# Expert weights of a hybrid block through a ring of eight 2 MB slots, gate/up in 4 MB transfers

### What is the reference?

```python
N_EXPERTS = 32; TOP_K = 4; D_EXPERT = D_MODEL = 1024; SEQ = 256

def clamped_swiglu(gu):
    gate, up = jnp.split(gu, 2, axis=-1)
    gate = jnp.minimum(gate, 7.0)
    up = jnp.clip(up, -7.0, 7.0)
    return gate * jax.nn.sigmoid(gate * 1.702) * (up + 1.0)

def moe_ffn(h, router_w, router_b, w_gu, b_gu, w_dn, b_dn):
    logits = h @ router_w + router_b
    top_v, top_e = lax.top_k(logits, TOP_K)
    gates = jax.nn.softmax(top_v, axis=-1)
    # for every expert e, over the tokens that chose it:
    #   y = clamped_swiglu(x @ w_gu[e] + b_gu[e]) @ w_dn[e] + b_dn[e]
    # out[token] += gate * y

x = x + moe_ffn(rms_norm(x, ffn_norm_g), router_w, router_b,
                w_gate_up, b_gate_up, w_down, b_down)
return rms_norm(x, final_norm_g)
```

### Which lines change?

The ring has eight slots; `spare` is no longer one. Gate/up weights come as 4 MB transfers over two neighbouring slots, four adjacent rows and 32 KB a partition; down weights stay at 2 MB. A pair is filled again once both of its halves are used. The normalised rows of the third norm are stored in the order in which weight rows lie on the partitions, so the gather and the router read them without a stride; the router weights and the gain are loaded in that order. (The passes for experts with more than 64 tokens are changed alike.)

```diff
-UNITS = 9
+UNITS = 8
...
     def gu_unit(e, q):
-        return a["w_gate_up"][e, 2 * P * q:2 * P * (q + 1), :].rearrange("(p k) n -> p k n", k=2)
+        return a["w_gate_up"][e, 4 * P * q:4 * P * (q + 1), :].rearrange("(p k) n -> p k n", k=4)
...
-    stream = []
+    stream, landed, fills = {}, {}, [0] * UNITS
     GU_AT, DN_AT = [0] * NE, [0] * NE
+    n_units = 0
     for e in range(NE + 1):
         if e < NE:
-            GU_AT[e] = len(stream)
-            stream += [gu_unit(e, q) for q in range(4)]
+            GU_AT[e] = n_units
+            for q in range(2):
+                stream[n_units] = (gu_unit(e, q), 2)
+                n_units += 2
         if e:
-            DN_AT[e - 1] = len(stream)
-            stream += [dn_unit(e - 1, j) for j in range(2)]
+            DN_AT[e - 1] = n_units
+            for j in range(2):
+                stream[n_units] = (dn_unit(e - 1, j), 1)
+                n_units += 1
+    for n in stream:
+        fills[n % UNITS] += 1
+        landed[n] = 16 * fills[n % UNITS]
...
-        units = [early[:, UW * i:UW * (i + 1)] for i in range(6)] + [rflat[:, UW * i:UW * (i + 1)] for i in range(2)] + [spare[:, :]]
-        assert len(units) == UNITS
+        def unit_buf(n, width):
+            i = n % UNITS
+            region, i = (early, i) if i < 6 else (rflat, i - 6)
+            return region[:, UW * i:UW * (i + width)]
...
             def unit(n):
-
+                src, width = stream[n]
                 if n >= UNITS:
-                    sp.wait_ge(s["unit_used"], n - UNITS + 1)
-                k = stream[n].shape[1]
-                sp.dma_start(units[n % UNITS].rearrange("p (k n) -> p k n", k=k), stream[n]).then_inc(unit_in[n % UNITS], 16)
+                    sp.wait_ge(s["unit_used"], n - UNITS + width)
+                sp.dma_start(unit_buf(n, width).rearrange("p (k n) -> p k n", k=4), src).then_inc(unit_in[n % UNITS], 16)
...
-                    for i in range(4):
+                    for i in (0, 2):
                         unit(i)
                 if n == DN_BEFORE:
-                    for i in range(4, 6):
-                        unit(i)
+                    unit(4)
...
-                    sp.dma_start(w_rt[:, :, :], a["router_w"].rearrange("(k p) n -> p k n", p=P)).then_inc(s["rt_in"], 16)
+                    sp.dma_start(w_rt[:, :, :].rearrange("p (q k) n -> p q k n", k=4), a["router_w"].rearrange("(q p k) n -> p q k n", p=P, k=4)).then_inc(s["rt_in"], 16)
...
             sp.wait_ge(s["proj_done"], N_END)
-            for n in range(6, 8):
-                unit(n)
-            sp.wait_ge(s["lg_mm"], 2)
-            for n in range(8, len(stream)):
-                unit(n)
+            for n in stream:
+                if n >= 6:
+                    unit(n)
...
-            def x_rows(k):
-                return slice(2 * P * (k // 2) + k % 2, 2 * P * (k // 2 + 1), 2)
...
-                        last = mm(PB[4 + k // 4][:, (k % 4) * P:(k % 4 + 1) * P], x3n[:, tt, x_rows(k)], Pg[:, tt, :, :].rearrange("p a b -> p (a b)"), tt == 0, tt == 1)
+                        last = mm(PB[4 + k // 4][:, (k % 4) * P:(k % 4 + 1) * P], x3n[:, tt, k * P:(k + 1) * P], Pg[:, tt, :, :].rearrange("p a b -> p (a b)"), tt == 0, tt == 1)
...
                 for q in range(4):
                     if q == 3 and e:
                         turn(e - 1)
-                    n = GU_AT[e] + q
-                    pe.wait_ge(unit_in[n % UNITS], 16 * (n // UNITS + 1))
-                    gu_unit_mm(units[n % UNITS], e, q).then_inc(s["unit_used"], 1)
+                    n = GU_AT[e] + q // 2 * 2
+                    if q % 2 == 0:
+                        pe.wait_ge(unit_in[n % UNITS], landed[n])
+                    gu_half_mm(unit_buf(n, 2), e, q).then_inc(s["unit_used"], 1)
...
             def scale_rows(n, t, src, dst):
                 dve.wait_ge(s["rinv_n"], 2 * n + t + 1)
-                ts(dst[:, t, :], src[:, t, :], stat[:, n, 2, t:t + 1], ALU.mult).then_inc(s["xn_n"], 1)
+                out, in_ = dst[:, t, :], src[:, t, :]
+                if n == 3:
+                    out, in_ = out.rearrange("p (q k m) -> p q m k", q=2, k=4), in_.rearrange("p (q m k) -> p q m k", q=2, k=4)
+                ts(out, in_, stat[:, n, 2, t:t + 1], ALU.mult).then_inc(s["xn_n"], 1)
...
-                gcol = {0: gain(0), 1: gain(2), 2: gain(1), 3: gain(3)}[n]
+                gcol = {0: gain(0), 1: gain(2), 2: gain(1), 3: gainF}[n]
```

More of the change, by code:

```diff
@@ L457, in _ @@
                         sp.wait_ge(s["x_done"], p * NE + e + 1)
-                        for q in range(4):
-                            w = a["w_gate_up"][bass.ds(e, 1), 2 * P * q:2 * P * (q + 1), :].rearrange("o (p k) n -> (o p) k n", k=2)
-                            sp.dma_start(units[q].rearrange("p (k n) -> p k n", k=2), w).then_inc(s["x_w"], 16)
+                        for q in range(2):
+                            w = a["w_gate_up"][bass.ds(e, 1), 4 * P * q:4 * P * (q + 1), :].rearrange("o (p k) n -> (o p) k n", k=4)
+                            sp.dma_start(unit_buf(2 * q, 2).rearrange("p (k n) -> p k n", k=4), w).then_inc(s["x_w"], 16)
                         for j in range(2):
                             w = a["w_down"][bass.ds(e, 1), 4 * P * j:4 * P * (j + 1), :].rearrange("o (p k) n -> (o p) k n", k=4)
-                            sp.dma_start(units[4 + j].rearrange("p (k n) -> p k n", k=4), w).then_inc(s["x_w"], 16)
+                            sp.dma_start(unit_buf(4 + j, 1).rearrange("p (k n) -> p k n", k=4), w).then_inc(s["x_w"], 16)
             for t in range(TT):
@@ L904, in gu_bias, with gu_half_mm @@
                     mm(PB[c // 2][64 * (c % 2):64 * (c % 2) + CAP, :], bselv[0:3 * NE, (e % 4) * CAP:(e % 4 + 1) * CAP], bspl[:, c * 512:(c + 1) * 512], True, False)
-            def gu_unit_mm(w, e, q):
+            def gu_half_mm(w, e, q):
                 for k in range(2 * q, 2 * q + 2):
                     for c in range(4):
-                        o = (k % 2) * 2 * D + c * 512
+                        o = (k % 4) * 2 * D + c * 512
                         last = mm(PB[c // 2][64 * (c % 2):64 * (c % 2) + CAP, :], xg[:, k, e % 2, :], w[:, o:o + 512], False, k == KT - 1)
@@ L970, in down @@
                     n = DN_AT[e] + j
-                    pe.wait_ge(unit_in[n % UNITS], 16 * (n // UNITS + 1))
-                    dn_unit_mm(units[n % UNITS], j).then_inc(s["unit_used"], 1)
+                    pe.wait_ge(unit_in[n % UNITS], landed[n])
+                    dn_unit_mm(unit_buf(n, 1), j).then_inc(s["unit_used"], 1)
             def scatter_mm(e, landed):
@@ L1012, in _ @@
                         n = 2 * i + e
-                        pe.wait_ge(s["x_w"], 96 * n + 96)
+                        pe.wait_ge(s["x_w"], 64 * n + 64)
                         gu_bias(e)
                         for q in range(4):
-                            last = gu_unit_mm(units[q], e, q)
+                            last = gu_half_mm(unit_buf(q // 2 * 2, 2), e, q)
                         last.then_inc(s["x_gu"], 1)
@@ L1022, in _ @@
                         for j in range(2):
-                            last = dn_unit_mm(units[4 + j], j)
+                            last = dn_unit_mm(unit_buf(4 + j, 1), j)
                         last.then_inc(s["x_y"], 1)
@@ L1047, in _ @@
             act.dma_start(w_bn[:, :, 2 * HEADS:], cols(w_in, C_NG, n=3 * HEADS)).then_inc(s["wba_in"], 16)
-            act.dma_start(gainF[:, :].rearrange("p (q k) -> p q k", k=2), a["ffn_norm_g"].rearrange("o (q p k) -> p (o q) k", p=P, k=2)).then_inc(s["gf_in"], 16)
+            act.dma_start(gainF[:, :].rearrange("p (q k) -> p q k", k=4), a["ffn_norm_g"].rearrange("o (q p k) -> p (o q) k", p=P, k=4)).then_inc(s["gf_in"], 16)
             for t in range(TT):
@@ L1610, in _ @@
             dve.memset(lwp[:, :, NE:], 3e38)
+            dve.wait_ge(s["gf_in"], 16)
             residual(N_XO, 1, 0)
```

### Where does the old version spend its time?

How to read it: one execution, slowest core, us unless ns; L and a number is a source line. 1 busy time by engine, 2 the same in 40 slices (tenths; PEclk the granted TensorE clock), 3 DMA queues, 4 the chain that set the end, 5 groups by cost and what they waited for, 6 DMA issues and landing times.

```text
span 1499.2 us, 16755 instructions
## 1 busy us (share of the span) xinstructions
PE 1392.5 (93%) x7108; PEld 773.2 (52%) x7108; DVE 432.3 (29%) x858; ACT 212.7 (14%) x441; POOL 70.0 (5%) x69
## 2 busy tenths in 40 slices
PE   8999999998889999999999998988998998989986
PEld 7887988877678774444343333332332332333322
DVE  3544760143331232222212212211221222122113
ACT  3114313222240120000000000000000000000001
POOL 1212100005200000000000000000000000000000
PEclk9999999999999999999999999999999999999998
DMA  7353333363126828999999999999999999999993
GB/s 244 116 159 94 113 120 106 106 219 127 40 82 249 313 89 353 429 428 429 428 428 430 428 429 429 430 427 429 429 429 428 430 429 428 429 428 429 430 429 161
DMA packets 91884, 470.53 MB, mean 314 GB/s; under 512 B 8187, under 2 KB 63828, under 8 KB 67236
## 3 DMA queue, kind: packets, MB, share of 16 engines
q1 hardware_dynamic: 88500, 468.02, 76.6%
q0 software_dynamic: 656, 1.27, 0.3%
q10 hardware_dynamic: 2656, 0.19, 0.1%
HBM read 468.39 MB, written 1.05 MB: 313 GB/s over the span
## 4 chain that ended last, share of the span: by engine, by line
PE 56%; DMA 35%; DVE 6%; ACT 2%; issue 1%; DVEq 0%; ACTq 0%; SPq 0%
PE psum L473 54%; DMA early<-in_w_gate_up 20%; DMA ring<-in_w_gate_up 8%; DMA early<-in_w_down 5%; DVE early L1329 2%; PE psum L477 2%; DVE mb L1454 1%; DMA spare<-in_w_in 1%; ACT big L1032 1%; DVE small L1555 1%; ACT early L1032 0%; DMA early<-in_mem 0%; DVE early L1335 0%; DVE small L1332 0%; DVE small L1329 0%
## 5 line engine op out<-in xcount | busy, mean ns | idle before, releaser
L473 PE MATMUL psum<-early,big 128*64 128x512 f32 (+1 forms) x2096 | 468.3, 591 | 39.6 <-DMA early<-in_w_down 19.8
L473 PEld LDWEIGHTS psum<-early,big 128*64 128x64 f32 (+1 forms) x2096 | 146.1, 138 | 324.8 <-issue 243.7
L473 PE MATMUL psum<-spare,ring 128*128 128x256 f32 x1088 | 249.6, 388 | 5.4 <-ACT early L1032 4.5
L473 PEld LDWEIGHTS psum<-spare,ring 128*128 128x128 f32 x1088 | 208.4, 194 | 37.7 <-ACT early L1032 4.9
L473 PE MATMUL psum<-ring,big 128*64 128x512 f32 (+1 forms) x864 | 194.7, 548 | 14.8 <-DMA ring<-in_w_gate_up 9.2
L1332 DVE TENSOR_SCALAR big<-psum 128x512 f32<-128x512 f32 x64 | 41.2, 686 | 479.4 <-PE psum L473 479.4
L1032 ACT ACTIVATE big<-psum 128x512 f32<-128x512 f32 x108 | 62.6, 596 | 776.2 <-PE psum L473 405.9
L1329 DVE TENSOR_TENSOR X<-X,psum 128x1024 f32<-128x1024 f32 (+1 forms) x72 | 80.8, 1159 | 237.5 <-PE psum L473 237.5
L473 PEld LDWEIGHTS psum<-ring,big 128*64 128x64 f32 (+1 forms) x864 | 81.8, 148 | 112.2 <-issue 77.7
L473 PE MATMUL psum<-big 128*128 128x128 f32 (+1 forms) x768 | 128.1, 395 | 1.4 <-ACT big L1032 1.4
L473 PEld LDWEIGHTS psum<-big 128*128 128x128 f32 (+1 forms) x768 | 83.7, 193 | 54.1 <-issue 52.5
(11 more groups left out here) (169 smaller groups left out, 726.9 us busy)
## 6 DMA issues: line engine op xcount, KB each, us to landing
early<-in_w_gate_up SPq DMA_DIRECT2D x86, 2048.0 KB, 38.8
early<-in_w_down SPq DMA_DIRECT2D x43, 2048.0 KB, 40.2
ring<-in_w_gate_up SPq DMA_DIRECT2D x32, 2048.0 KB, 39.1
ring<-in_w_in SPq DMA_DIRECT2D x34, 1024.0 KB, 5.0
spare<-in_w_down SPq DMA_DIRECT2D x11, 2048.0 KB, 39.1
ring<-in_w_down SPq DMA_DIRECT2D x10, 2048.0 KB, 40.2
spare<-in_w_gate_up SPq DMA_DIRECT2D x10, 2048.0 KB, 37.4
ring<-in_xattn_w_kv SPq DMA_DIRECT2D x4, 1024.0 KB, 5.0
```

Of the source, the lines that this page charges most:

```text
L473: return pe.matmul(out, lhsT, rhs, start=start, stop=stop)
```

### How long did it take before?

| | us |
|---|---|
| median of 3 runs | 1500.62 (1499.58 to 1500.69) |
| the profiled execution, its own time | 1501.04 |
| its span in the trace | 1499.2 |
| TensorE busy | 1392.5 (93%) |
| VectorE busy | 432.3 (29%) |
| ScalarE busy | 212.7 (14%) |
| GpSimd busy | 70.0 (5%) |
| queue q1 (all weights), share of 16 DMA engines over the span | 76.6% |
| chain of work that ended last | PE 56%, DMA 35%, DVE 6% |

### What happened to the run time?

The kernel needs nearly the same time, 0.45% more.

| | before | after |
|---|---|---|
| median, us | 1499.58 (9 runs, 1494.79 to 1500.69) | 1505.25 (9 runs, 1499.94 to 1509.58) |
| ratio, 95% interval | | 1.0045 (1.0023 to 1.0066) |
| span of the profiled execution, us | 1499.2 | 1506.7 |
| TensorE busy, us | 1392.5 | 1400.9 |
| mean granted TensorE clock | 0.99 | 0.976 |

A forecast was written before the change was run, and what follows sets the result against it. From 576 us on the weight stream, with DMA engines full at 429 GB/s, was taken to bound the kernel. 1500.6 + 4.9 (lost slot) + 0.5 (store) - 3.6 (rate) = 1502.4 us, range 1497.5 to 1507.0.

The forecast's parts named there:

- no change above 0.2%: Whole kernel: time within 0.2% of before, chance 0.52; faster by over 0.2% 0.12, slower by over 0.2% 0.36.
- What bounds the kernel: From 576 us on: the weight stream bounds the kernel, DMA engines full at 429 GB/s, 2 MB taking 4.89 us.
- The lost slot: Ahead of the first slot return: the ninth 2 MB transfer moves from idle time to the saturated stretch, +4.9 us.
- The store: Store of the normalised rows, before the first expert: now strided, it takes longer than 0.75 us, +0.5 us.
- The rate: Weight stream: 32 KB packets for two thirds of the bytes save half of 7.3 us, counted as -3.6 us.
- Waiting for a whole pair: Refilling ring slots in the stream: two down transfers issued in between cover the wait, later the backlog grows; costs little.
- the last pair: End of the stream: last gate/up pair lands as one, its halves worked off while the down transfers land, 0.

### Why the time fell inside the predicted range, and above its likeliest value

The prediction was 1502.4 us, 1.8 above its starting point of 1500.6 (a median of three runs), with the largest chance on no change above 0.2%. The range of 1497.5 to 1507.0 held, but the kernel is slower by more than 0.2%: 1505.25 us against 1499.58, ratio 1.0045 (1.0023 to 1.0066), and in a second comparison 1504.21 against 1499.39. So the difference is 4.8 to 5.7 us and not 1.8. The main cause is the one that the prediction named: a 2 MB transfer that used to run while the DMA engines were otherwise idle now runs in the saturated stream, which alone makes the kernel 5 us slower.

**What bounds the kernel.** The prediction said that from 576 us on the kernel follows its weight stream and that only the start and the rate of the stream count. It held. The sharpest sign of it: with the store of the normalised rows put back and the gather at a stride of four rows, TensorE did 58 us more work under the stream. The whole kernel took only 3.6 us more by the medians (four runs), about what the one gather ahead of the stream grew by (from 3.73 to 7.52 us).

**The lost slot, +4.9 us: the main cause, and right.** Before, one 2 MB transfer ran into `spare` while the router worked and the DMA engines were otherwise idle. With eight slots they stand still until TensorE returns the first slot, and the 2 MB, 4.89 us at 429 GB/s, run in the saturated stretch. The kernel before with only its ninth slot taken away took 1504.44 us against 1499.39, ratio 1.0035 (1.0021 to 1.0048). The changed kernel with that one transfer put back into the idle time took 1500.19, ratio 1.0010 (0.9995 to 1.0025), where the changed kernel itself took 1504.21, ratio 1.0034; the kernel before stood at 1499.4 us in both comparisons. (That variant also issues one pair in halves, so that the stream has work. It leaves a gap, 368 GB/s from 580 to 600 us against 406, and in its trace the stream delivers the last gate/up weights only 1.6 us sooner.) A ring that is too shallow later in the stream is not the cause: with eight slots and 2 MB transfers the stream carried 343.13 MB from 650 to 1450 us, with nine 342.98.

**The store, +0.5 us: the instruction right, its place in the sum wrong.** It does take 1.25 us instead of 0.75. But the gather no longer strides by two and takes 3.73 us instead of 3.92, and the kernel before with the ordered store alone ran at a ratio of 0.9989 (0.9974 to 1.0003). In its trace the first slot comes back 0.2 us later, counted from the last transfer ahead of the routing (21.66 us against 21.45), so the term is nearer 0.2 than 0.5. What the prediction did not see is what the store is worth: four rows a partition would otherwise double the gather. The Trainium skill, "SBUF — State Buffer", section "Door 1: The DMA port swizzle (why `[64,N]` ≈ `[32,N]`)", speaks of 16-byte cachelines and at least two hits a line for full bandwidth. The measurements agree with that sentence: every second float32 costs 5%, every fourth, one hit a line, 102%. They do not agree with the same passage's "4 fp32" if that is read as a stride that is free.

**The rate, -3.6 us: the size right, measured -4.2.** The prediction fitted a constant of 14 ns a packet over short strided and long packets together, and took half of it. The stream carried 344.60 MB instead of 342.98 in 800 us, 0.47%, worth 4.2 us. With 15,756 packets instead of 23,552 over 16 engines, that is 7.6 ns a packet, about half of 14: the halving was a hedge, and it hit. With the transfers cut to 2 MB again the stream carried 343.12 MB. The Trainium skill, "DMA: Bandwidth & Descriptors", section "Where 436 GB/s comes from", gives a ceiling of 435.2 GB/s; 431 stays under it.

**Waiting for a whole pair, 0: mis-sized at the start, right at the end.** The prediction argued that the down transfers cover the wait for a pair of slots. Just after the restart they don't quite: from 580 to 600 us the stream moves 406 GB/s in the second trace of the changed kernel and 430 before, 24 GB/s over 20 us, or 1.1 us of stream. Later the backlog covers it. It also said that the last pair, landing as one, costs nothing, and that holds but for TensorE's clock. These rows are TensorE's first group of work behind the landing of the last gate/up weights, in the kernel before, with the ninth slot alone taken away, in the changed kernel (second trace) and in the changed kernel with its pairs cut in halves:

```profile
1457.53 3.65 PE L473 MATMUL psum<-ring,big 128*64 128x512 f32 x16 [0.51 <-DMA ring<-in_w_gate_up]
```
```profile
1457.58 3.65 PE L470 MATMUL psum<-early,big 128*64 128x512 f32 x16 [0.56 <-DMA early<-in_w_gate_up]
```
```profile
1459.71 5.35 PE L481 MATMUL psum<-early,big 128*64 128x512 f32 x16 [2.65 <-DMA early<-in_w_gate_up]
```
```profile
1467.33 5.35 PE L483 MATMUL psum<-early,big 128*64 128x512 f32 x16 [2.69 <-DMA early<-in_w_gate_up]
```

From there to the end of the span the kernel before takes 41.7 us (1499.2 - 1457.53) and the changed one 42.2 (1501.9 - 1459.71). In each, one group of 16 matmuls behind the longest wait runs slow: 4.98 us before, two transfers further on, and 5.35 in the changed kernel, instead of 3.65. That explains 0.4 of the 0.5 us.

**The sum.** By the traces, the time from the first slot return to the landing of the last gate/up weights is 882.4 us before (1457.53 - 575.17), 887.1 with the ninth slot alone taken away (1457.58 - 570.49), 887.1 in the changed kernel with its pairs cut in halves (1467.33 - 580.21) and 884.5 in the changed kernel (1459.71 - 575.25). So the lost slot costs 4.7 us and the 4 MB transfers give back 2.7, which is the rate less the waits for a pair. With 0.5 us at the end and 0.2 for the store it makes 2.7 us, the difference of the spans (1501.9 and 1499.2), and near the forecast of 1.8.

The times say more, 4.8 us by the medians. The profiled execution of before took 1501.04 us, 1.65 above the median of 1499.39, and that of the changed kernel 1503.66, 0.55 below the median of 1504.21. These 2.2 us lie in executions that were not traced, and their cause stays open. The granted clock goes with them: of the 25 runs of before in that comparison, those under 1498 us have a mean clock of 0.992 or 0.993, those over 1501 us 0.988 to 0.990. In the first comparison TensorE's clock is seen at work: in the profiled execution of the changed kernel, 1508.44 us, TensorE ran at 1.2 GHz from 561 to 570 us and returned the first slot 5.0 us later than before; in the second trace of the same kernel it did not. Such stretches also fall elsewhere ahead of the stream. The kernel before ran at a clock of 0.66 from 210 to 220 us where the kernel with only the ninth slot taken away ran at 1.00; that one reached the routing 4.7 us sooner, and 3.0 us of its lead arose between 212 and 235 us. Whether the change makes them likelier isn't shown: of the five traces of kernels with the ordered store two show one during routing, of the three without it none. Nor is it shown in the times that 4 MB transfers are worth their 2.7 us: cut in halves the kernel ran at 1.0040 (1.0024 to 1.0056) against 1.0034.

### What carries over to other kernels?

When a stream saturates the DMA engines to the end, as here, every byte that can land before the saturated stretch begins is worth its full time, and every buffer given up just before it costs that much: 2 MB here, 5 us. Count what the engines move in their last idle stretch, not how deep the ring is on average. Going from 16 to 32 KB packets for two thirds of the bytes brought 0.47% of rate, so weigh such a gain against the buffer and the waits for a whole pair that it costs. Before packing more rows into a partition, look at what stride the consumer is left with: from two float32 to four the gather went from 3.92 to 7.52 us. And before reading a difference of a few us from two traces, look at where each profiled execution lies among the runs of its kernel.

### What did the runs show of the hardware?

- Weight loads of 128x128 float32 matmuls from SBUF: a gather of 32 takes 3.73 us with unit stride, 3.92 with a stride of two elements and 7.52 with four; one load 192, 196 and 329 ns.
- A VectorE multiply by a column over 128x1024 float32, written with a stride of 128 elements, takes 1.19 to 1.37 us against 0.75 for the contiguous store.
- With two thirds of the bytes in 32 KB packets the stream runs at 431 GB/s, with all of its weights in 16 KB packets at 429.
- One 1.2 GHz stretch of TensorE of about 9 us during the routing costs the chain ahead of the stream 4.9 us (26.57 us from the last issue ahead of the routing to the first slot return, against 21.66 in the other trace of the same kernel); the nine executions of the changed kernel spread over 9.6 us (1499.94 to 1509.58). That such stretches make the whole spread was not traced.
- TensorE waits fewer but longer times for pairs. Its waits for the stream from 600 to 1460 us (us in total, times, longest), the three largest of before and all of the changed kernel's second trace:

```profile
PE psum L473 <- DMA early<-in_w_gate_up: 18.9, 31, 1.2
PE psum L473 <- DMA early<-in_w_down: 17.1, 15, 1.2
PE psum L473 <- DMA ring<-in_w_gate_up: 9.2, 12, 1.8
```
```profile
PE psum L481 <- DMA early<-in_w_gate_up: 44.6, 27, 2.6
PE psum L481 <- DMA ring<-in_w_gate_up: 13.9, 6, 2.7
```

All together they are 54.0 us in 71 waits before and 58.5 us in 33 after, and the mean clock falls from 0.99 to 0.98. After its longest waits TensorE often works at 1.2 GHz for a while. In the changed kernel's second trace its 13 longest waits from 600 us on take 2.4 to 2.7 us each; after nine of them the next group of matmuls is slowed, after four it isn't. Before, there is one wait as long, near the end. An example of a slowed group and one that is not are these two of equal work, at the last pair in the first trace of the changed kernel, the first after a wait of 2.63 us (granted clock 0.62 from 1464 to 1468 us):

```profile
1464.51 5.35 PE L481 MATMUL psum<-early,big 128*64 128x512 f32 x16 [2.63 <-DMA early<-in_w_gate_up]
...
1470.47 3.65 PE L481 MATMUL psum<-early,big 128*64 128x512 f32 x16
```

The Trainium skill, "TensorE: Matmul & The Clock Gate", section "HAM oscillation — how this bites in real kernels", says that waits for DMA between groups of matmuls put the clock down. The trace agrees for most of the long waits, with 5.35 us against 3.65, and not for all: in the changed kernel with one transfer put back into the idle time, the group behind a wait of 2.62 us took 3.65.
